# Six projection groups of Hyena placed inside the last Hgrn head, and the folds of the transform placed among the projections

**Trace summary.** How to read it: one execution, slowest core, us unless ns; L and a number is a source line. 1 busy time by engine, 2 the same in 40 slices (tenths; PEclk the granted TensorE clock), 3 DMA queues, 4 the chain that set the end, 5 groups by cost and what they waited for, 6 DMA issues and landing times. The chain is left out here.

```text
span 4522.7 us, 61624 instructions
## 1 busy us (share of the span) xinstructions
PE 4240.8 (94%) x26949; PEld 3690.0 (82%) x26949; DVE 1269.4 (28%) x3047; ACT 674.3 (15%) x1675; POOL 239.8 (5%) x132
## 2 busy tenths in 40 slices
PE   8799988999968999999998999999968999999995
PEld 4577775577438999999998888888538999999995
DVE  6424452254380000000001453442580000000003
ACT  0122221100221110101101311111221110110111
POOL 0000000000210000000000300000210000000001
PEclk8999999999989999999999999999989999999998
DMA  7410001031326788878786201000426777777775
GB/s 287 152 44 26 22 4 33 24 138 59 120 86 240 292 305 290 305 284 311 279 298 239 84 29 45 26 24 20 154 88 219 274 280 280 277 273 281 276 278 203
DMA packets 147414, 785.39 MB, mean 174 GB/s; under 512 B 14792, under 2 KB 51304, under 8 KB 101258
## 3 DMA queue, kind: packets, MB, share of 16 engines
q1 hardware_dynamic: 137930, 747.89, 44.6%
q0 software_dynamic: 9216, 33.56, 3.5%
HBM read 725.20 MB, written 56.20 MB: 173 GB/s over the span
## 5 line engine op out<-in xcount | busy, mean ns | idle before, releaser
L1749 PE MATMUL PS<-arena 128*128 128x144 f32 x11264 | 1441.9, 287 | 7.0 <-ACT arena L1784 6.5
L1749 PEld LDWEIGHTS PS<-arena 128*128 128x128 f32 x11264 | 1406.9, 190 | 8.1 <-ACT arena L1784 7.3
L1734 PE MATMUL PS<-arena 128*128 128x144 f32 x5632 | 743.4, 286 | 0.0
L1734 PEld LDWEIGHTS PS<-arena 128*128 128x128 f32 x5632 | 711.3, 190 | 4.5 <-issue 4.5
L1842 DVE TENSOR_TENSOR arena<-PS,arena 128x144 f32<-128x144 f32 x352 | 108.4, 308 | 2005.4 <-ACT arena L1810 2005.4
L1810 ACT ACTIVATE arena<-PS 128x144 f32<-128x144 f32 x352 | 102.5, 291 | 1716.0 <-PE PS L1749 1716.0
L2222 PE MATMUL PS<-arena 128*128 128x256 f32 x1152 | 259.5, 384 | 11.0 <-DVEq L2549 11.0
L1385 PE MATMUL PS<-arena 128*128 128x512 f32 x576 | 259.3, 605 | 5.3 <-PEq L2592 4.8
L2174 PE MATMUL PS<-arena 128*128 128x256 f32 x1152 | 253.2, 380 | 1.7 <-ACT arena L2390 1.7
L2222 PEld LDWEIGHTS PS<-arena 128*128 128x128 f32 x1152 | 219.7, 193 | 41.5 <-issue 12.1
L2174 PEld LDWEIGHTS PS<-arena 128*128 128x128 f32 x1152 | 218.3, 191 | 31.9 <-issue 2.8
(11 more groups left out here) (330 smaller groups left out, 3341.6 us busy)
## 6 DMA issues: line engine op xcount, KB each, us to landing
arena<-expert_panels SPq DMA_DIRECT2D x352, 1536.0 KB
arena<-ada_w SPq DMA_DIRECT2D x6, 4096.0 KB, 14.0
arena<-ada_w SPq DMA_DIRECT2D x12, 2048.0 KB
arena<-odd_w_in SPq DMA_DIRECT2D x16, 1024.0 KB, 5.7
arena<-hgrn_w SPq DMA_DIRECT2D x20, 512.0 KB, 4.0
arena<-filter_spectra SPq DMA_DIRECT2D x36, 256.0 KB, 2.7
mid_rows<-arena SPq DMA_DIRECT2D x18, 512.0 KB, 2.9
filter_spectra<-arena SPq DMA_DIRECT2D x16, 512.0 KB, 3.8
```

The source lines that it names most:

```text
L1734: m = pe.matmul(PS[:, m_ // 3, m_ % 3 * SLOTS:m_ % 3 * SLOTS + SLOTS], s.w2[n % RING][:, m_ * P:(m_ + 1) * P], s.hid[:, f, :], start=f == ...
L1749: m = pe.matmul(PS[:, 6 + n % 2, q * 256:q * 256 + SLOTS], s.w13[n % RING][:, q, k, :], s.xs[e % 2][:, k, :], start=k == 0, stop=k == KD - 1)
```

**Timings so far.**

| | us |
|---|---|
| median of three runs (lowest to highest) | 4527.57 (4525.58 to 4528.26) |
| the profiled execution: its own time | 4524.45 |
| its span in the profile | 4522.7 |
| TensorE busy (PE) | 4240.8, 94% |
| VectorE busy (DVE) | 1269.4, 28% |
| ScalarE busy (ACT) | 674.3, 15% |
| stretch 622.0 to 681.5 (last head): PE busy, DVE busy, granted clock | 40.78, 42.09, 0.83 |
| stretch 681.5 to 697.0 (end of the head to the first Hyena group) | 5.41, 4.59, 0.65 |
| stretch 697.0 to 904.0 (Hyena projections) | 197.51, 48.50, 0.99 |
| stretch 904.0 to 915.0 (last convolution and the folds) | 0.16, 10.14, 0.68 |

**Computes.**

```python
def even_mixer(u, s0, w_in, w_out, lb, norm_w, conv_w, conv_b, ...):
    proj = u @ w_in
    q, i, zf, zb, g = jnp.split(proj[..., :5 * A_WIDTH], 5, axis=-1)      # Hgrn, A_WIDTH = 512
    hv, hx1, hx2 = jnp.split(short_conv(proj[..., 5 * A_WIDTH:], conv_w, conv_b), 3, axis=-1)   # 3 x 512
    ...
    o, s_new = bidir_scan(...)                                            # four heads of 128
    o = o * lax.rsqrt(jnp.mean(o * o, -1, keepdims=True) + LN_EPS) * norm_w
    y_a = o * silu(g)
    y_b = hyena(hv, (hx1, hx2), filt, fbias)      # z = gate * (irfft(rfft(z) * rfft(k)) + d * z), twice
    return jnp.concatenate([y_a, y_b], axis=-1) @ w_out, s_new
```

**Change tried.** Twelve half groups (four of the eight products of a group each) of Hyena's column blocks 0 and 1 are done by TensorE behind steps of the last Hgrn head: two behind the diagonal product, one behind each of levels 0 to 4, two behind the state products, two behind the output, one behind its transpose. Their copies to `raw` are put among ScalarE's steps of that head. The weights of blocks 0 to 3 and the convolution's coefficients are loaded during `Hgrn`. In `HyenaIn`, 30 groups remain; the semaphores of filling and copying count groups in place of blocks, folds 0 to 5 follow convolutions 5 to 10, and folds 6 and 7 follow the last convolution. The loads of the tables are issued at three moments in place of one. `HyenaIn`'s buffers move from 16384 to 9216.

```diff
+        EARLY = {N_DIAG: (0, 1), N_LEV: (2,), N_LEV + 1: (3,), N_LEV + 2: (4,), N_LEV + 3: (5,), N_LEV + 4: (6,),
+                 N_U + 1: (7, 8), N_O: (9, 10), N_YT: (11,)}
+
...
                     if h + 2 < A_H:
                         for j in range(3):
                             s.weights(sp, h + 2, j)
+                    if h == A_H - 2:
+                        sp.wait_ge(s.pfull, PT * (A_H - 1) + 9)
+                        s.hyena.load_conv(sp)
+                        for c in range(2):
+                            s.hyena.load(sp, c)
                     sp.wait_ge(s.sok, 2 * h + 2)
                     for d in range(2):
                         sp.dma_start(O["new_state_hgrn"][0, 0, d, h], s.S[d][:, NL, :]).then_inc(s.sv, 16)
                     if h + 2 < A_H:
                         for j in range(3, 5):
                             s.weights(sp, h + 2, j)
+                for c in range(2, 4):
+                    s.hyena.load(sp, c)
                 sp.wait_ge(s.sv, 32 * A_H)
...
+                else:
+                    for i in EARLY.get(n, ()):
+                        if i in (0, 2):
+                            pe.wait_ge(s.pevac, PT * A_H - 1 + i // 2)
+                        s.hyena.early_half(pe, i)
...
                             m = pe.transpose(s.tile(N_YT, c), s.o[:, c, :], ident)
                     m.then_inc(s.full, 1)
+                    s.pe_ahead(pe, h, N_YT)
...
+                    def early(group):
+                        if h == A_H - 1:
+                            s.hyena.early_evac(act, group)
                     ahead(*AHEAD[N_DIAG])
+                    early(0)
                     for l in range(7):
                         if l < 6:
                             s.pair_keys(act, h, l + 1)
                         ahead(*AHEAD[N_LEV + l])
+                        if l in (1, 3):
+                            early((l + 1) // 2)
...
                     ahead(*AHEAD[N_TK + 1], *AHEAD[N_U + 1])
+                    early(3)
                     act.wait_ge(s.full, NJ * h + N_O + 1)
                     for b in range(3):
                         act.activation(s.sq[:, 3 * b:3 * b + 3, :], s.third(N_O, b), ACT.Square).then_inc(s.sqd, 1)
                     if h + 1 < A_H:
                         s.pair_keys(act, h + 1, 0)
                     ahead(14, 15)
+                    early(4)
                     act.wait_ge(s.ssum, h + 1)
                     act.activation(s.ss[:, 1, :], s.ss[:, 0, :], ACT.Sqrt).then_inc(s.rt, 1)
...
                     for b in range(3):
                         m = act.copy(s.yT[:, h, b * NCH:(b + 1) * NCH], s.banks(N_YT)[:, b, 0:NCH])
                     m.then_inc(s.yev, 1)
+                    early(5)
...
+        FOLDS = {5: (0,), 6: (1,), 7: (2,), 8: (3,), 9: (4,), 10: (5,), 11: (6, 7)}
+
...
+                s.cw, s.cols = at(base + 2048, P, parts=48), at(base + 2048 + P, 4, 12)
+                s.raw = [at(base + 2304 + b * 1156, 1155) for b in range(2)]
+                s.y = [at(base + 2304 + 2312 + b * 1156, 1153) for b in range(2)]
...
+            def load(s, sp, c):
+                if c >= 4:
+                    sp.wait_ge(s.full, 3 * (c - 3))
+                elif c >= 2:
+                    sp.wait_ge(s.gfull, 3 * (c - 1))
+                c0 = 5 * AW + c * P
+                sp.dma_start(s.W[c % 2], I["even_w_in"][0, :, c0:c0 + P]
+                             .rearrange("(k p) n -> p k n", p=P)).then_inc(s.wl[c % 2], 16)
+
+            def sync(s, sp):
+                s.conv_next.load_first(sp)
+                for c in range(4, 12):
+                    s.load(sp, c)
+                sp.wait_ge(s.full, 30)
+                s.conv_next.load_forward(sp)
+                sp.wait_ge(s.conv, 12)
+                s.conv_next.load_inverse(sp)
+
+            def early_half(s, pe, i):
+
+                g, part = divmod(i, 2)
+                c, n = divmod(g, 3)
+                if part == 0:
+                    if g >= 2:
+                        pe.wait_ge(s.gev, g - 1)
+                    pe.wait_ge(s.wl[c], 16)
+                for k in range(4 * part, 4 * part + 4):
+                    m = pe.matmul(PS[:, 6 + g % 2, 0:NCH], s.W[c][:, k, :], s.uT[:, k, n * NCH:(n + 1) * NCH],
+                                  start=k == 0, stop=k == KD - 1)
+                if part:
+                    m.then_inc(s.gfull, 1)
+
+            def early_evac(s, act, g):
+                act.wait_ge(s.gfull, g + 1)
+                s.keep(act, g // 3, g % 3, PS[:, 6 + g % 2, 0:NCH]).then_inc(s.gev, 1)
+
+            def keep(s, act, c, n, ps):
+
+                raw = s.raw[c % 2]
+                if n < 2:
+                    return act.copy(raw[:, 1 + n * NCH:1 + (n + 1) * NCH], ps)
+                act.copy(raw[:, 769:1025], ps[:, 0:256])
+                return act.copy(raw[:, 1026:1154], ps[:, 256:384])
...
-                for c in range(12):
+                for c in range(2, 12):
                     pe.wait_ge(s.wl[c % 2], 16 * (c // 2 + 1))
-                    if c:
-                        pe.wait_ge(s.evac, c)
                     for n in range(3):
+                        if c > 2:
+                            pe.wait_ge(s.evac, 3 * (c - 3) + n + 1)
                         for k in range(KD):
                             m = pe.matmul(PS[:, n, 0:NCH], s.W[c % 2][:, k, :], s.uT[:, k, n * NCH:(n + 1) * NCH],
                                           start=k == 0, stop=k == KD - 1)
-                    m.then_inc(s.full, 1)
-                    if 0 < c <= 8:
+                        m.then_inc(s.full, 1)
+                        if c == 2 and n == 1:
+                            turn(0)
+                    if c <= 8:
                         turn(c - 1)
 
             def act(s, act, ch):
-                act.wait_ge(s.pads, 1)
-                for c in range(12):
-                    act.wait_ge(s.full, c + 1)
-                    if c >= 2:
-                        act.wait_ge(s.conv, c - 1)
-                    raw = s.raw[c % 2]
-                    act.copy(raw[:, 1:385], PS[:, 0, 0:NCH])
-                    act.copy(raw[:, 385:769], PS[:, 1, 0:NCH])
-                    act.copy(raw[:, 769:1025], PS[:, 2, 0:256])
-                    act.copy(raw[:, 1026:1154], PS[:, 2, 256:384]).then_inc(s.evac, 1)
-                    if 0 < c <= 8:
+                for c in range(2, 12):
+                    act.wait_ge(s.conv, c - 1)
+                    for n in range(3):
+                        act.wait_ge(s.full, 3 * (c - 2) + n + 1)
+                        s.keep(act, c, n, PS[:, n, 0:NCH]).then_inc(s.evac, 1)
+                        if c == 2 and n == 1:
+                            s.act_turn(act, 0)
+                    if c <= 8:
                         s.act_turn(act, c - 1)
+                    for i in FOLDS.get(c - 1, ()) + (FOLDS[11] if c == 11 else ()):
+                        s.conv_next.act_fold(act, i)
...
-                    dve.wait_ge(s.evac, c + 1)
+                    if c < 2:
+                        dve.wait_ge(s.gev, 3 * c + 3)
+                    else:
+                        dve.wait_ge(s.evac, 3 * (c - 1))
...
+                    for i in FOLDS.get(c, ()):
+                        if i % 4 == 0:
+                            dve.wait_ge(s.tevac, 4 + i)
+                        s.conv_next.fold(dve, ch, i)
...
-            def load_tables(s, sp):
+            def load_first(s, sp):
+                sp.dma_start(s.ctx, I["dft_ctx"].rearrange("p a b c -> p a (b c)")).then_inc(s.cl, 16)
+                for kt in range(9):
+                    sp.dma_start(s.H[:, kt], specD[0, kt]).then_inc(s.hl[kt], 16)
+
+            def load_forward(s, sp):
                 for kt in range(8):
                     sp.dma_start(s.fwd[:, kt], I["fold_fwd"][:, kt]).then_inc(s.fl[kt], 16)
+
+            def load_inverse(s, sp):
                 sp.dma_start(s.inv, I["fold_inv"]).then_inc(s.il, 16)
 
             def sync(s, sp):
-                sp.dma_start(s.ctx, I["dft_ctx"].rearrange("p a b c -> p a (b c)")).then_inc(s.cl, 16)
-                for r in range(4):
+                for r in range(1, 4):
                     for kt in range(9):
-                        if r:
-                            sp.wait_ge(s.hu, 9 * (r - 1) + kt + 1)
+                        sp.wait_ge(s.hu, 9 * (r - 1) + kt + 1)
                         sp.dma_start(s.H[:, kt], specD[r, kt]).then_inc(s.hl[kt], 16)
...
+            def act_fold(s, act, i):
+                act.wait_ge(s.fd, i + 1)
+                v = s.hv if i < 4 else s.hx1
+                act.copy(v[:, 4 + i % 4, :], s.dif[i % 2]).then_inc(s.fa, 1)
+
             def act(s, act, ch):
-                for i in range(8):
-                    act.wait_ge(s.fd, i + 1)
-                    v = s.hv if i < 4 else s.hx1
-                    act.copy(v[:, 4 + i % 4, :], s.dif[i % 2]).then_inc(s.fa, 1)
...
             def dve(s, dve, ch):
```

(23 more changed lines are left out.)

**Effect.** Run time went down by 1.1%.

| | before | after |
|---|---|---|
| median, lowest to highest, us | 4527.59, 4525.58 to 4528.26 (4 runs) | 4479.03, 4478.09 to 4482.51 (4 runs) |
| the profiled execution: its own time | 4524.45 | 4478.26 |
| its span | 4522.7 | 4476.5 |
| TensorE busy | 4240.8 | 4225.7 |

The change takes 48.6 us away; the ratio is 0.9891, with a 95% interval of 0.9879 to 0.9902. The forecast was -38.5 us. TensorE has the same 26,949 records, and its busy time falls by only 15.1 us: most of the gain is idle time of TensorE that is now used. (The counts in the views are records. Each of these fp32 products leaves two, so a half group of four products is x8, a group x16, and a level of nine products x18; a transpose leaves one.)

The account below looks back on a forecast made before the run. TensorE was taken to bound the Hyena projections, and the loop through VectorE the last head. Terms -31.7 - 7 + 2 - 2.9 = -39.6 us, taken as 38.5, gave 4489 us, range 4480 to 4500.

Parts of the forecast that it names:

- The head grows by 2 us: Last Hgrn head: first product of the remaining blocks at 698.3 in place of 696.30, so 2 us longer.
- the halves that don't fit: Head: two behind the diagonal product delay level 1 about 2.5 us; two behind states last 5.3 against 4.1; last, 2.6.
- the distance of 5.2 us between levels: Head: the loop through VectorE sets 5.2 us per level, so a level and a half, 4.9 us, fit.
- the forecast's delays of 2.5 and 1.2 us: Head: level 1 about 2.5 us late, some recovered; halves behind the states last 5.3 us where TensorE waited 4.1.
- The transpose comes about 4 us later: Head's output: ScalarE copies group 4 before the norm's root, so the transpose comes about 4 us later than at 687.46.
- The last half and the weights that were already there: Head's end: last half adds 2.6 us before the stage's end; early loads take away 3.4 (coefficients) and 2.6 (weights).
- -31.7 - 7: Hyena projections: six groups removed, 31.7 us, and about 7 of the 8.6 us of waits for ScalarE's copies between blocks.
- 2.9 us go: Between projections and transforms: six folds already done, two with a copy need about 3.5 of 6.3 us, saving 2.9.
- The margin: Whole kernel: the sum of -39.6 us was taken as 38.5 for handshakes not seen.

**Why the prediction was right on the cause and wrong on the size.**

The kernel takes 48.6 us less (4527.59 to 4479.03). The forecast was 38.5 less, with 4480 as the lower bound, and the time lies 1 us outside the range. That work of a later stage fits into TensorE's waits in the last head was right. Two terms failed. The head was forecast 2 us longer and became 2.3 us shorter, mostly because the forecast took the pace of its levels as fixed, and that pace depends on TensorE's clock. The hand-overs between column blocks were priced at 7 us by their recorded waits and were worth about 11.

**The main cause.** The change puts twelve half groups behind steps of the last Hgrn head. So six of Hyena's 36 projection groups, 31 us of TensorE's work, run in the last Hgrn head, where TensorE had spent much of its time waiting for VectorE. With the same halves placed behind the head instead (and with them only the loads of the weights of blocks 2 and 3), the kernel took 4511.08 us, some 30 us more, and the waits of the head (13.6 us in front of the levels, 4.1 in front of the output products, 4.0 in front of the transpose) were back. With twelve half groups of products that nobody reads (idle halves below) added at the same places to the old kernel, the head did not get longer but 1.1 us shorter (64.09 to 63.00 us, from the diagonal product to the end of the output's transpose). Of the 28.5 us of eleven such halves, an estimate from TensorE's busy time (41.35 us before, 59.23 with them) puts 19.0 into idle time and the rest into time that the head's own products no longer took, since the granted clock rose from 0.81 to 1.00.

**"The head grows by 2 us": it shrank by 2.3.** This is the first mis-sized term. The forecast had 72.5 us from the diagonal product to the first remaining group, and 68.2 were measured. It counted the halves that don't fit (two behind the diagonal product, two behind the state products, the last one), a later root of the norm behind a copy, and against them the loads that no longer make TensorE wait.
- It carried most of the delay of the first level through the head. Level 1 did start 3.1 us late (13.0 us behind the diagonal product in place of 10.0), but by level 6 the delay was 0.4 us (35.4 against 35.0). The forecast took the distance of 5.2 us between levels as the price of the loop through VectorE. That mean hid the clock: levels that took 3.7 to 4.2 us were followed 5.3 to 5.8 us later by the next, levels of 2.25 us after 4.2 to 4.3, and in the trace before the granted clock was 0.50 in a level of the first kind and 1.00 in one of the second (the two rows below). With the clock at 1.00 a level and its half come every 4.6 us with no idle time, so there the pace is now TensorE's own and not VectorE's. From level 1 to level 6 it was 25.1 us before, 22.4 with the change, 22.4 in the old kernel with idle halves, and 25.1 again with the halves behind the head.
- So the output products began 51.1 us after the diagonal product, against 50.3 before; the forecast's delays of 2.5 and 1.2 us would have put them up to 3.7 us later. They then ran in 5.75 us in place of 7.34, with the clock already up, as forecast.
- "The transpose comes about 4 us later", since ScalarE copies a finished group before it takes the root of the norm: it came 1.0 us later, relative to the diagonal product. The copy does delay the root: ScalarE's table load for it began 60.0 us after the diagonal product, and 58.2 with idle halves that need no copies. But half of this passes behind the two halves that stand there: TensorE waited 0.66 us, and the transpose began 62.7 us after the diagonal product, against 61.9 with idle halves.
- The last half and the weights that were already there came out as forecast: no wait for weights or coefficients is left (3.4 and 2.6 us before), and 0.67 us for the stage's end.

The two kinds of level before the change (columns: stretch; its length, busy times and counts of TensorE's products, its weight loads, VectorE, ScalarE and GpSimd, then the granted clock, DMA share, GB/s):

```profile
635.79:639.90 4.11, 4.11 (x18) 3.88 (x18) 3.15 (x5) 1.15 (x1) 0.00 (x0) 0.50 0.00 0
656.71:658.90 2.19, 2.19 (x18) 2.05 (x18) 2.19 (x4) 0.00 (x0) 0.00 (x0) 1.00 0.00 0
```

ScalarE's order, seen in the timeline of the changed kernel from 681 to 693.5 us: the copy (L1072), then the load of the root's table, then the root.

```profile
684.23 0.48 ACT L1072 COPY arena<-PS 128x384 f32<-128x384 f32 x1 [1.33 <-PE PS L1059]
684.73 1.28 ACT L930 ACT_TABLE_LOAD   x1
686.02 0.21 ACT L930 ACTIVATE arena<-arena 128x9 f32<-128x9 f32 x1
```

**"-31.7 - 7" for the projections (six groups and the waits between blocks): -43.9.** The groups were right: at full clock 144 records, nine groups, take 46.61 us, so six groups are 31.1 us. The hand-overs, where TensorE had waited for ScalarE's copies of a whole block before it began the next, were priced at 7 of the 8.6 us of recorded waits. This is the second mis-sized term, for they were worth about 11: eight of them 0.75 us (blocks 17.21 us apart before, 16.46 after) and the three without a transpose in front about 1.7. The recorded wait leaves some 0.2 us of each out. That fits the records: in an unbroken stream they overlap (one lasts 0.49 us and they start 0.32 us apart on average), and where TensorE waits that overlap is lost. With the copies taken block by block again in the changed kernel, nine hand-overs cost 9.1 us, of which 7.0 were recorded as waits. The last 1.8 us was not in the forecast at all. The first block used to start after 2.6 us of idle, with the clock at 0.50, and took 17.45 us in place of 15.65. The first 3 us of the projections, before and then after, show it:

```profile
696.30:699.30 3.00, 3.00 (x5) 1.79 (x6) 0.00 (x0) 0.00 (x0) 0.00 (x0) 0.50 0.32 78
```

```profile
692.97:695.97 3.00, 3.00 (x10) 1.82 (x10) 2.75 (x6) 0.00 (x0) 0.00 (x0) 1.00 0.81 248
```

0.50 is the lower of TensorE's two levels, 1.2 of 2.4 GHz, and in these 3 us TensorE made 5 records of products in place of 10. In the Trainium skill, "TensorE: Matmul & The Clock Gate", section "What's actually happening", it says that "the default state is throttled, and activity releases the throttle"; the head with idle halves agrees (0.81 to 1.00 with nothing changed but TensorE's activity).

**"2.9 us go" in front of the transforms: 3.8 went,** and with the folds alone put back 3.5 came back (4483.45 us). The term itself was right: from the first fold behind the last convolution to the first transform product it was 6.3 us before and 3.5 after. The other 1.0 us lies ahead of the first fold; with the copies by block again 0.8 of it came back.

**Not foreseen: 2.0 us given back.** The transforms start at the low clock before and after, but it rises later: the first 128 records of products take 1.0 us more and the first output products another 1.0. This stretch takes 239.92 us before and 241.96 after. It isn't the folds (with them put back it is the same 241.96) nor the halves' place (241.92) nor the copies (241.82); those three kernels share the early loads of the spectra and coefficients and the new program order. The length of the idle time in front doesn't explain it either: the output products stand behind a wait of 3.57 us in both kernels. The cause was not tested and stays open.

**The margin had the wrong sign.** The terms summed to -39.6 us, and the forecast was rounded to -38.5 for unseen costs of handshakes. The handshakes that the change removes were what was under-priced. The terms as measured are -2.3 for the head, -43.9 for the projections, -3.8 in front of the transforms and +2.0 in them, in all -47.9 us unrounded, and the medians differ by 48.6. The forecast missed 4.3 us in the head, 5.2 in the projections, 0.9 in front of the transforms and 1.1 by the rounding; the 2.0 us that it didn't foresee were the only miss the other way.

**What can't be told.** The parts of the program that hold none of the changed work differ by some us from kernel to kernel. With idle halves the median was 5 us lower than before, and the trace from the head to the next stage explains 0.05 us of it. Behind the transforms all four traces of kernels with the early loads are some 3 us longer than the two of kernels without (3370.7 to 3371.9 against 3367.1 and 3367.9 us), and no run tests whether the change causes it. So the last 2 to 3 us of any of these totals are not attributed.

**What to carry to other kernels.**

Where a chain through two engines leaves one of them waiting step after step, small pieces of later work are nearly free there (here 31 us of them added 2.5 us to the head). Where the waits went with a lower clock of TensorE the pieces pay twice: the distance of the chain's steps has to be read at the clock that they will have, not at the one they had. Cut the piece so that it and a step together fit into the old distance of the steps. Here half a group of 2.6 us and a level of 2.0 came every 4.6 us, where the levels had started 5.2 us apart on average; the half is longer than the recorded waits of 1.6 to 2.0 us between most levels, and it fitted since the level itself became shorter. And look at what the consumer of the piece does to its own engine's order, since that can hold back a step of the chain. In pricing a hand-over that goes away, compare the distance of the starts of two blocks with their time at full rate, not the recorded wait: here 11 against 8.6 us. The idle time before a stage has a price in clock as well, here 1.8 us in the first block.

**What the runs showed of the hardware.**

- More work on TensorE made its chain shorter: 11 half groups of products that nobody reads, added to the old kernel's last head, raised the granted clock of the head from 0.81 to 1.00 and shortened it from 64.09 to 63.00 us. The 18 records of a level took 2.25 to 4.18 us in the last head before (3.16, 4.18, 3.95, 2.25, 3.67, 2.25 and 2.95 in order), and 2.17 to 2.40 from level 1 on with the halves between them; level 0 took 3.16 in both.
- The clock's recovery after idle time is not a fixed price. In front of the transforms TensorE was idle for 11.7 us before the change, and the granted clock was 0.50, 0.66 and 1.00 in the first three slices of 2 us. After 7.9 us of idle with the change, and after 11.4 us with the folds put back, it was 0.50, 0.50 and 0.63. The longer idle time did not cost more.
- At a hand-over TensorE loses more than the recorded wait: 0.56 us recorded and 0.79 us from start to start with a transpose in front, 7.0 and 9.1 us over nine of them.
